# Channel norms of a fused two-block network: squares added on GpSimd before the norm's matmul, and the norm placed behind the first tile of the next product

**Profile.** One profiled execution on the slowest core, in us unless ns is written; L12 is line 12 of the kernel. 1 busy time (PEld: TensorE's weight loads), 2 busy tenths in 40 slices (PEclk: granted clock), 3 DMA queues, 4 the chain that ended last, 5 costly groups with the idle time before them and its releaser, 6 DMA issues.

```text
span 3215.4 us, 49814 instructions
## 1 busy us (share of the span) xinstructions
PE 2926.0 (91%) x20374; PEld 2672.0 (83%) x20374; DVE 1860.0 (58%) x2611; ACT 1291.8 (40%) x2102; POOL 697.6 (22%) x442
## 2 busy tenths in 40 slices
PE   7887999999998899888799979999898899998898
PEld 6777899977997899777789968887676799898798
DVE  7754596665756754775456452222555577675654
ACT  5511453344535563451146332222541443443443
POOL 3532151001522151453215111110000020120220
PEclk9988999978999999998899989999896799999899
DMA  4300376613664466430037622322220388686353
GB/s 155 118 14 1 111 233 212 194 60 107 222 203 125 157 219 209 125 118 21 1 113 230 216 71 92 96 90 90 88 79 1 129 295 274 210 270 205 126 182 126
DMA packets 127809, 449.07 MB, mean 140 GB/s; under 512 B 13880, under 2 KB 19040, under 8 KB 127584
## 3 DMA queue, kind: packets, MB, share of 16 engines
q1 hardware_dynamic: 127584, 445.89, 42.8%
HBM read 444.77 MB, written 1.06 MB: 139 GB/s over the span
## 4 chain that ended last, share of the span: by engine, by line
PE 46%; DVE 6%; ACT 1%; issue 1%; DMA 0%; SPq 0%; DVEq 0%; ACTq 0%
PE PS L640 13%; PE PS L642 13%; PE PS L641 13%; PE PS L655 1%; PE PS L806 1%; PE PS L682 1%; PE PS L812 1%; DVE RBUF L1214 1%; PE PS L817 1%; PE PS L1075 1%; PE PS L1073 0%; ACT WH L461 0%; PE PS L1050 0%; PE PS L1037 0%; PE PS L760 0%
## 5 line engine op out<-in xcount | busy, mean ns | idle before, releaser
L640 PE MATMUL PS<-UH,WH 128*128 128x272 f32 (+2 forms) x3752 | 1151.9, 307 | 61.5 <-ACT TMP L1545 15.1
L642 PE MATMUL PS<-UH,WL 128*128 128x272 f32 (+2 forms) x3752 | 1130.9, 301 | 0.0
L641 PE MATMUL PS<-UL,WH 128*128 128x272 f32 (+2 forms) x3752 | 1130.9, 301 | 0.0
L461 ACT ACTIVATE WH<-WR 128x1024 fp32r<-128x1024 f32 (+1 forms) x693 | 724.9, 1047 | 895.3 <-PE PS L642 887.9
L467 DVE TENSOR_TENSOR WL<-WR,WH 128x1024 fp32r<-128x1024 f32 (+1 forms) x556 | 678.1, 1220 | 701.6 <-ACT WH L461 694.9
L640 PEld LDWEIGHTS PS<-UH,WH 128*128 128x128 f32 x3752 | 717.7, 191 | 125.2 <-issue 75.3
L641 PEld LDWEIGHTS PS<-UL,WH 128*128 128x128 f32 x3752 | 722.1, 192 | 19.7
L642 PEld LDWEIGHTS PS<-UH,WL 128*128 128x128 f32 x3752 | 718.8, 192 | 19.7
L640 PE MATMUL PS<-HR,WH 128*128 128x272 f32 (+2 forms) x1728 | 525.8, 304 | 0.0
L642 PE MATMUL PS<-HR,WL 128*128 128x272 f32 (+2 forms) x1728 | 514.1, 297 | 0.0
L641 PE MATMUL PS<-HR,WH 128*128 128x272 f32 (+2 forms) x1728 | 512.3, 296 | 0.0
(11 more groups left out here) (356 smaller groups left out, 2633.7 us busy)
## 6 DMA issues: line engine op xcount, KB each, us to landing
WR<-in_mlp_w SPq DMA_DIRECT2D x256, 512.0 KB, 4.2
WR<-in_ffn_wi SPq DMA_DIRECT2D x176, 512.0 KB, 4.0
SCR<-in_w_mod SPq DMA_DIRECT2D x144, 512.0 KB, 4.6
WR<-in_dn_w_in SPq DMA_DIRECT2D x66, 512.0 KB, 3.5
WR<-in_ffn_wo SPq DMA_DIRECT2D x64, 512.0 KB, 3.8
WR<-in_da_w_in SPq DMA_DIRECT2D x24, 512.0 KB, 3.5
WR<-in_ffn_wo SPq DMA_DIRECT2D x32, 384.0 KB, 3.0
WR<-in_w_in SPq DMA_DIRECT2D x19, 512.0 KB, 3.6
```

The source lines that it names most:

```text
L461: e.activation(weight_parts(u)[0], weight_raw(u), ACT.Copy).then_inc(*up("act_hi", ("hi", u)))
L640: e.matmul(o, hi[:, k - k0, :], h, start=k == 0, stop=False)
L641: e.matmul(o, hi[:, k - k0, :], l, start=False, stop=False)
L642: last = e.matmul(o, lo[:, k - k0, :], h, start=False, stop=k == p.K // 128 - 1)
```

**Starting point.**

- median of 3 runs: 3223.23 us (3218.93 to 3223.3)
- profiled execution: 3217.58 us, its span 3215.4 us
- mean granted TensorE clock: 0.932
- TensorE busy: 2926.0 us, 91%
- VectorE, ScalarE, GpSimd busy: 58%, 40%, 22%
- share of the chain that ended last: PE 46%, DVE 6%, ACT 1%

**Task.**

```python
u = rmsnorm(h, norm_mix_w[layer])           # h * rsqrt(mean(h*h, axis=-1) + eps) * weight
h = h + keep * mixer(u)
u = rmsnorm(h, norm_mlp_w[layer])
h = h + keep * (square(relu(u @ w1)) @ w2)
...
x = x + 0.5 * m[2] * swiglu(modulate(x, norm_g[l, 0], m[0], m[1]), wi, wo)
```

**Change tried.** TensorE gives two matmuls per norm in place of eight. GpSimd adds squares 0 to 6 into one buffer (`pool_add`, six adds; the buffer is the second half of RBUF, or a part of SCR for the context's sum); TensorE multiplies that sum and square 7 with the ones. All squares are made by ScalarE; `dve_square` is gone. A square's buffer is now freed by the add that read it. In front of the first network's input products (`dn_in`, `da_in`, `lru_x`, `w1`) the two matmuls move behind the first tile, at "ev" of m = 0, and with them `act_sqrt` on ScalarE and `dve_reciprocal` on VectorE. In the second network they stay ahead of the next product. The norm's PSUM bank is no longer held over a whole product. At the start all eight inputs come first and then the eight squares; for ("x", 0) and ("x", 5) eight squares in a row go to ScalarE and six adds to GpSimd.

```diff
-        def mm_norm(e, nid, k, T, c=0, opens=True, closes=True):
-            if k == 0 and opens:
-                banks.take(("norm", nid), hold=True)
+        def mm_norm(e, nid, T, c=0):
+            banks.take(("norm", nid))
+            if c == 0:
                 e.wait_ge(*freed("norm", nid))
-            squares.take((nid, k, c))
-            e.wait_ge(*at("sq", nid, k, c))
-            e.matmul(ps("norm", nid)[:, c:c + T], ones, square(nid, k, c)[:, 0:T], start=k == 0, stop=k == 7) \
-                .then_inc(*up("pe_sum", ("sum", nid, k, c)))
-            if k == 7 and closes:
-                banks.drop(("norm", nid))
+            o = ps("norm", nid)[:, c:c + T]
+            e.wait_ge(*at("sum", nid, 6, c))
+            e.matmul(o, ones, squares_sum(nid, c)[:, 0:T], start=True, stop=False)
+            e.wait_ge(*at("sq", nid, 7, c))
+            e.matmul(o, ones, square(nid, 7, c)[:, 0:T], start=False, stop=True).then_inc(*up("pe_sum", ("sum", nid, 7, c)))
...
 in pe_mlp
                     mm_block(e, ("w1", l), m, u, ...)
                     mm_step(e, u)
+                elif what == "ev" and m == 0:
+                    mm_norm(e, ("n", l, 1), T1)
...
-                elif what == "late":
-                    mm_norm(e, ("n", l + 1, 0), m, T)
...
 in act_mlp
-            act_sqrt(e, ("n", l, 1), (7, 0), 128, T1, 1.0 / 1024, "free", "tile", before, ...)
...
+                elif what == "ev" and m == 0:
+                    act_sqrt(e, ("n", l, 1), (7, 0), 128, T1, 1.0 / 1024, "free", "tile", before, ...)
...
-        def act_square(e, nid, k, src, done, c=0, every=False):
-            if k % 2 or every:
...
+        def act_square(e, nid, k, src, done, c=0):
+            e.wait_ge(*at(*done))
+            e.wait_ge(*square_free(nid, k, c))
+            e.activation(square(nid, k, c)[:, 0:src.shape[-1]], src, ACT.Square).then_inc(*up("act_step", ("sq", nid, k, c)))
...
+        def pool_add(e, nid, k, T, c=0):
+            if 1 <= k < 7:
+                o = squares_sum(nid, c)[:, 0:T]
+                e.wait_ge(*at("sq", nid, k, c))
+                if k > 1:
+                    e.wait_ge(*at("sum", nid, k - 1, c))
+                e.tensor_tensor(o, square(nid, 0, c)[:, 0:T] if k == 1 else o, square(nid, k, c)[:, 0:T], ALU.add) \
+                    .then_inc(*up("pool_step", ("sum", nid, k, c), *([("sum", nid, 0, c)] if k == 1 else [])))
+
+        def pool_gemm(e, g, *norms):
             for what, m, u in G[g].walk():
                 if what == "block":
                     split_low(e, u + 2)
+                elif what == "late":
+                    for nid, T in norms:
+                        pool_add(e, nid, m, T)
```

More of the change, by code:

```diff
@@ L891, in pe_diffattn @@
                              lambda k: [("uh", 1, 0, k), ("ul", 1, 0, k)])
+                elif what == "ev" and m == 0:
+                    mm_norm(e, ("n", 1, 0), T1)
             banks.take(("lam",))
@@ L943, in pe_rglru @@
                              lambda k: [("uh", 2, 0, k), ("ul", 2, 0, k)])
+                elif what == "ev" and m == 0:
+                    mm_norm(e, ("n", 2, 0), T1)
             for n in range(4):
@@ L968, in pe_rglru @@
                              lambda k: [("yh", 2, k), ("yl", 2, k)])
-                elif what == "late":
-                    mm_norm(e, ("n", 2, 1), m, T1)
+            take_squares((("n", 2, 1), 0))
         def pe_swiglu(e, i, T, gi, go, nid, Tn):
@@ L984, in pe_swiglu @@
                     mm_step(e, u)
-                elif what == "late":
-                    mm_norm(e, nid, m, Tn)
+            take_squares((nid, 0))
+            mm_norm(e, nid, Tn)
             if gi in STEPS_OF:
@@ L1151, in tensor @@
             pe_mlp(e, 3)
-            for k in range(8):
-                mm_norm(e, ("x", 0), k, 256, 256, opens=False)
+            take_squares((("x", 0), 256))
+            mm_norm(e, ("x", 0), 256, 256)
             pe_swiglu(e, 0, 512, ("f1i", 0), ("f1o", 0), ("x", 1), 512)
@@ L1275, in act_heads @@
             for h in range(n):
-                act_square(e, ("hn", L), h, O(h), done(h), every=True)
+                act_square(e, ("hn", L), h, O(h), done(h))
             act_sqrt(e, ("hn", L), (n - 1, 0), 16, T, scale)
@@ L1318, in act_deltanet @@
             so_far(e, "dn_start", L)
-            rows = ("tile", ("w1", 2), 31) if L == 3 else ()
-            act_sqrt(e, ("n", L, 0), (7, 0), 128, T1, 1.0 / 1024, *((("free",) + rows) if L == 3 else ()))
             join(e, "dn_start", L)
@@ L1407, in act_mlp @@
             before = {0: ("dn_in", 0), 1: ("da_in", 1), 2: ("lru_g", 2), 3: ("dn_in", 3)}[l]
-            act_sqrt(e, ("n", l, 1), (7, 0), 128, T1, 1.0 / 1024, "free", "tile", before, {0: 32, 1: 23, 2: 7, 3: 32}[l])
             if l == 0:
@@ L1414, in act_mlp @@
                     split_high(e, u + 2)
+                elif what == "ev" and m == 0:
+                    act_sqrt(e, ("n", l, 1), (7, 0), 128, T1, 1.0 / 1024, "free", "tile", before, {0: 32, 1: 23, 2: 7, 3: 32}[l])
                 elif what == "late":
@@ L1434, in act_diffattn @@
             so_far(e, "da_start")
-            act_sqrt(e, ("n", 1, 0), (7, 0), 128, T1, 1.0 / 1024, "free", "tile", ("w1", 0), 31)
             join(e, "da_start")
@@ L1439, in act_diffattn @@
                     split_high(e, u + 2)
+                elif what == "ev" and m == 0:
+                    act_sqrt(e, ("n", 1, 0), (7, 0), 128, T1, 1.0 / 1024, "free", "tile", ("w1", 0), 31)
             e.wait_ge(*at("lam"))
@@ L1487, in act_rglru @@
             so_far(e, "lru_start")
-            act_sqrt(e, ("n", 2, 0), (7, 0), 128, T1, 1.0 / 1024, "free", "tile", ("w1", 1), 31)
             join(e, "lru_start")
@@ L1498, in act_rglru @@
                 elif what == "ev":
+                    if m == 0:
+                        act_sqrt(e, ("n", 2, 0), (7, 0), 128, T1, 1.0 / 1024, "free", "tile", ("w1", 1), 31)
                     e.wait_ge(*at("cin", 2, m))
@@ L1692, in scalar @@
                         split_high(e, u)
+            for k in range(8):
+                act_square(e, ("n", 0, 0), k, HB[:, k, :], ("h", 0, 0, k))
             e.activation(CS[:, :, 0], par("c", 0, 8), ACT.Silu).then_inc(*up("act_step"))
@@ L1779, in dve_deltanet @@
                 elif m == 0:
+                    dve_reciprocal(e, ("n", L, 0), 128, T1)
+                    e.wait_ge(*at("r", ("n", L, 0)))
                     e.wait_ge(*at("tile", g, 0))
@@ L2108, in dve_swiglu @@
                     dve_step(e, u)
-                elif what == "late":
-                    dve_xsquares(e, nid, m, Tn, ("xx", nid[1], m))
-                else:
+                elif what == "ev":
                     if T == 512:
@@ L2228, in dve_mixer @@
                     split_low(e, u + 2)
-                elif what == "late":
-                    dve_xsquares(e, ("x", 2), m, 256, ("xx", 2, m))
-                else:
+                elif what == "ev":
                     dve_xadd(e, ("wout2", 0), m, 256, MV[:, 4, m:m + 1], 2)
@@ L2293, in dve_pool @@
                         .then_inc(*up("dve_step", ("xx", 5, m), ("free", "po", m)))
-            for k in range(8):
-                dve_xsquares(e, ("x", 5), k, 256, ("xx", 5, k))
         def vector(e):
@@ L2416, in gpsimd @@
                 split_low(e, u)
+            for k in range(8):
+                pool_add(e, ("n", 0, 0), k, T1)
             pool_deltanet(e, 0)
@@ L2435, in gpsimd @@
             pool_mlp(e, 3)
-            pool_swiglu(e, 0, 512, ("f1i", 0), ("f1o", 0))
+            for k in range(8):
+                pool_add(e, ("x", 0), k, 256, 256)
+            pool_swiglu(e, 0, 512, ("f1i", 0), ("f1o", 0), ("x", 1), 512)
             pool_modulate(e, 1)
@@ L2454, in gpsimd @@
                 split_low(e, RAWS["w_pool", half] + 2)
-            pool_swiglu(e, 5, 256, ("f2i", 1), ("f2o", 1))
+            for k in range(8):
+                pool_add(e, ("x", 5), k, 256)
+            pool_swiglu(e, 5, 256, ("f2i", 1), ("f2o", 1), ("x", 6), 256)
         loaded = [0]
```

88 lines of the change are left out of this document (40 added, 48 removed).

**Estimate beforehand.** TensorE was taken as the bound, slowed by norm products and waits for VectorE's squares. Savings 40.4 + 22 + 4.5 + 7.8 + 3.5 less losses 1.1, 2 and 1 gave 74.1 us off: 3149 us, range 3130 to 3178.

**After the run.** The edit saved 2.5% of the run time.

The changed kernel takes 3140.53 us (median of four runs, 3137.28 to 3144.52) beside 3223.27 us of the kernel before (median of four, 3218.93 to 3224.12): a ratio of 0.9747, interval 0.973 to 0.9763. The forecast was 3149 us, range 3130 to 3178, and faster with a chance of 0.94; both held. The profiled execution took 3138.52 us with a span of 3136.6, where before had 3217.58 and 3215.4: 78.8 us less in the span, 74.1 forecast.

What follows compares the result with a forecast made beforehand.

Steps and rivals of the forecast that it cites:

- removed products: Fourteen norms inside product streams each lose six of eight norm products on TensorE: 40.4 us saved.
- waits inside the stream: TensorE no longer waits for squares between product blocks, mainly in down projections: 22 us saved.
- half clock: TensorE no longer drops to 1.2 GHz after long waits for squares; four such losses avoided: 4.5 us saved.
- boundaries, less the RG-LRU input: Norm moved behind the next product's first tile at seven layer boundaries: 7.8 us saved, less 1.1 at the RG-LRU input.
- between the networks: Second half of the second block's first norm, squares and adds in a row: reciprocal earlier, 3.5 us saved.
- start: First norm of the program: second weight block waits for six adds in a row, 2 us lost.
- two table-load ends: First and a middle feed-forward, ScalarE loads a table ahead of square 6, so add 6 comes late: 1 us lost.
- pool mixer: Norm behind the pool mixer, squares and adds in a row: 0 gain, within 1 us.
- rival 3: Norm products are hidden, not on the path: no change, 3223 us; chance 0.02.
- Rival 1: TensorE's waits only change owner, to low parts, so wait and clock gains of 26.5 us fail: 3176 us; chance 0.14.
- Rival 2: GpSimd's 84 adds in streams delay VectorE's low parts, using up their slack: 42 us slower, 3265 us; chance 0.04.
- Rival 4: Larger gains in waits, clock, boundaries and the lone chain, no losses: 90.5 us off, 3133 us; chance 0.10.

Runs made afterwards that it cites:

- squares alone: Kernel before with every square made by ScalarE, its eight products per norm kept and no adds: 3179.63 us, ratio 0.9866.
- run without adds: Changed kernel with no add made, squares 0 to 5 left out and the two products taking squares 6 and 7: 3131.47 us, ratio 0.9719.
- run with the norm ahead: Changed kernel with norm products, root and reciprocal again ahead of the next product at the seven first-network boundaries: 3155.47 us, ratio 0.9791.
- the start as before: Changed kernel with the program's first norm again gathered by eight products ahead of the first product: 3136.26 us, ratio 0.9734.

**Why the prediction was right.**

By its own terms, in us saved in the spans:

| term | forecast | measured | from |
|---|---|---|---|
| removed products | 40.4 | 39.9 | the 84 products in the trace with squares alone, none with a wait: 42 take 19.2, 36 take 15.5, 6 take 5.1 |
| waits inside the stream | 22 | 25 | 26 gaps of over 0.3 us in the trace of before, less 0.12 each |
| half clock | 4.5 | up to 6.8 | four stretches of 3.4 us at half clock beside norms (from 507, 538, 2736 and 2948 us), none after |
| boundaries, less the RG-LRU input | 6.7 | 4.9 | steps from squares alone to the changed kernel, less 2.76 for six products each: 4 x 1.17 at the MLPs and 0.25 for the other three |
| between the networks | 3.5 | 5.1 | the reciprocal, 17.54 and 12.40 |
| start | -2 | -3.0 | first landmark; 2.6 by undoing it |
| two table-load ends | -1 | -0.7 | 2.30 and 2.99 us from product to product at one, 0 at the other |
| pool mixer | 0 | +0.2 | 9.49 and 9.33 us |
| sum | 74.1 | 78.2 | span 78.8 |

The sum is nearer to the span than its rows are sure. The clock's row is an upper bound, and 3.3 us that the changed kernel loses in two stages ("Left open", below) stand in no row, so that about 4 us of the gain are found in none either.

**Products and boundaries.** The price of 0.46 us from a step of 0.71 held for all three widths (0.46, 0.43, 0.86), and with it rival 3, by which the products were hidden, fell. The boundary's 1.1 us came at the four MLPs (1.17). At the three layer inputs it did so in part: counted up to the layer's output product, products and boundary together gave 3.0 and 3.3 us at layers 1 and 3, where 3.9 were forecast (at the input itself 3.6 and 4.0 were there), and 2.3 at the RG-LRU's, where the forecast had 2.8.

**Waits and clock, the mis-sized term.** The forecast had 26.5 us for both and the trace of before held some 32. Inside the four windows the 12 waits are 19.0 us, as forecast. What was short was the estimate for the stretches outside them ("I take 3"): they hold 6.0, in 14 waits, most of them steps of 0.52 us to a norm product instead of 0.12, one at the head of each output product of a layer and four in each down projection of layers 1 and 2. The move of the squares is enough to remove them: that run keeps all products, has no such step in a stream, and gains 41 us.

**Rival 1** (waits change their owner) fell: waits for low parts rose by 0.5 and 1.0 us. Squares on VectorE do no harm once a GpSimd chain stands between them and TensorE (3144.12 us): TensorE meets the sum only at the end of the product, not eight times inside it. What ended the waits is thus either edit: squares that come in time, or a product that no longer asks for each.

**Rival 2** (adds cost the low parts their slack) fell by its own test: with the adds doubled the streams lose nothing. One of the forecast's signs of being wrong did appear, adds of over 1.1 us (35 of 102), without what it was to be a sign of. An add in a stream is long because it starts beside a low part and waits for it, the low part stays at 1219 ns, and what VectorE loses it loses in UL, inside its slack. Of the start's sign, a wait of TensorE of 4 to 5 us near 18 us, 1.2 us came, at 22.8; the 4.4 us wait was VectorE's.

**Rival 4** (more than that) was right in two of its terms, waits of 25 us (26) and 5.1 between the networks (5.3); the boundaries (4.9 for 9.8), the clock (6.8 at most for 9) and the start kept the time above its 3133 us.

**Adds in a row.** They were rightly named as the place where the change costs, with the start at the wide side of its bounds: half clock at 35 to 42 us did come. All of them cost 8 us (run without adds), which the forecast met only in the sum, since the squares' move, which it priced together with them, gives 7.5 between the networks. There the forecast took 3.5 between 2.5 (a lock for every add) and 5.3 (none), and 5.1 came. The step that was off is what the adds pay for the lock. The forecast let each of six adds wait for one VectorE instruction (2.8 us); the trace has no such wait, adds of 0.72 us every 0.87 as without a neighbour, and four scalings of 0.94 instead of 0.48 us, which VectorE had time for. The rule of the Trainium skill ("SBUF — State Buffer", section "Who interferes with whom"), by which a VectorE instruction with two SBUF inputs and a GpSimd instruction that reads SBUF contend, agrees with the trace; the 2.5 us that the forecast drew from it doesn't.

**The median.** Of the 8.5 us between 3149 and 3140.5, 5.0 are the terms (79.1 us between the profiled executions, 74.1 forecast), and 3.6 the assumption that the profiled execution lies 5.6 below the median: after, it lies 2.0 below.

**Left open.** Between the first product and the output product of layer 0 the changed kernel loses 1.6 us and in the mixer 1.7, and neither has an add. The run with the norm ahead, whose start and layer 0 are the same code, loses 0.2 in the first of them, so the adds or the place of the first norm need not be the cause: its first half-clock stretch behind the start lies at 22 to 26 us and not at 35 to 42. In the experiments the mixer's losses go with a half-clock stretch of 17 us or more; no run tells what places it.

**What to carry to other kernels.**

A small product inside a dense stream of products costs its own step and, above all, each wait for its input: price both from the step between its neighbours. Summing on an idle engine was free here where the stream gave it a tile's time for each add, though VectorE's instruction beside it took twice its time; where the pieces come in a row, feeding TensorE directly was 2 to 3 us faster at each of three places. Read the length of single instructions, not of a merged row: it shows who waits for whom. Before a difference of under 0.2% is put down to an edit, see whether it lies in the stages that the edit touches.

**What the runs showed of the hardware that wasn't expected.**

- **The place of the weight buffers changes the product step.** With them 544 bytes further, products of 256 columns came 851 instead of 835 to 100 us (0.1175 instead of 0.1198 us each), with 512 columns every 0.229 instead of 0.233 us, and with 272 columns in 0.126 instead of 0.125, all at full granted clock. It is worth 19 us here by the medians, a quarter of the whole change. The cause wasn't looked for, and other distances weren't tried.
- **Half-clock stretches move in untouched code.** In the mixer's heads one lasts 3.4 us in some kernels (before, the changed one, the start as before) and 17 to 27 in others, and the step there is then 3.6 to 5.6 us worse in the kernels whose product step is the same.
- **A GpSimd add and a VectorE instruction with two inputs in SBUF hold each other up.** In these rows the one that begins later is the longer. An add of 272 columns took 0.76 us alone and 1.08 begun 0.78 us into a low part, which kept its 1.23; a UL begun beside the add took 1.01 us instead of 0.50, a scaling 0.94 instead of 0.48, while the add kept its 0.72 us.
